# Residuals added by accumulating DMA and three convolution units moved to the second window, in a hybrid encoder block

### What is the reference?

```python
h = rms_norm(x, g_mix_pre)
u = h @ w_mix_in                                  # (4096, 1024) @ (1024, 3072)
y_conv = short_conv_mixer(u[..., :1536], conv_w, g_conv_out)   # B * conv3(C * h), group norm
y_att = diff_attention(u[..., 1536:], lam, g_subln, lambda_init) # 4 heads, 2 maps of 64, ALiBi
mix = concat([y_conv, y_att]) @ w_mix_out
x = x + rms_norm(mix, g_mix_post)                 # first residual: x1
h = rms_norm(x, g_ffn_pre)
f = (silu(g) * v) @ w_ffn_down                    # g, v = split(dwconv3(h @ w_ffn_up) + b), 2816 each
x = x + rms_norm(f, g_ffn_post)                   # second residual: the output
```

### Which lines change?

Three things. (1) Both post norms now multiply by the gain and by the reciprocal root in one VectorE pass; the GpSimd passes, the xr buffers and their loads are gone. The residual is added by a DMA that GpSimd issues with `accum_op=add`: x is added onto `mix` in SBUF, and the normed feed-forward `fb` is added onto x1, which has been stored in the output tensor itself (the scratch x1_s is gone). (2) The last three convolution units stand at the head of window 1 instead of the end of window 0, whose held-back first 12 steps are gone. (3) The tanh of the gate stands at step G + 7 instead of G + 5 (capped by the reuse of its buffers), GpSimd's product at most one step later, and the tail deals out 5 matmuls a step instead of 7. The lambda vectors come as a tensor of their own, and the statistics tiles and ycw lie at other addresses.

```diff
-LAG = 5
-TAIL_RATE = 7
+LAG = 7
+TAIL_RATE = 5
+NCARRY = 3
 def window_products(c):
     if c == 0:
-        for i in range(NCONV + 1):
-            if i < NCONV:
-                out += [("H", i, 0), ("C", i, 0)]
-            if 0 < i < NCONV:
+        for i in range(NCONV - NCARRY):
+            out += [("H", i, 0), ("C", i, 0)]
+            if i > 0:
                 out.append(("B", i - 1, 0))
...
+    if c == 1:
+        for i in range(NCONV - NCARRY, NCONV):
+            out += [("H", i, 0), ("C", i, 0), ("B", i - 1, 0)]
+        out.append(("B", NCONV - 1, 0))
...
-            at, left, count, hold = 0, UNITS[todo[0][0]], 0, 128 + 12 if c == 1 else -1
+            at, left, count, hold = 0, UNITS[todo[0][0]], 0, -1
...
+    def tanh_at(b, j):
+        jj = 22 * b + j + NGB
+        s = due("G", b, j) + LAG
+        return s if jj >= 22 * NCH else min(s, due("G", jj // 22, jj % 22) - 1)
...
         def sp_ycw(e):
                 if b == 0:
-                    yield turn_of(NCONV - 1) + 4
-                    for d in d_yo:
-                        e.wait_ge(d, 16 * NCONV // 4)
+                    yield due("C", NCONV - 1, 0) + 2
+                    e.wait_ge(v_d, v_at("C", NCONV - 1, 0))
+                    for fc in range(4):
+                        e.wait_ge(d_yo[NCW * fc % 4], 16 * (NCW * fc // 4 + 1))
...
         def sp_x1(e):
                     yield due("1", b, 0) + 6 + 2 * i
-                    e.wait_ge(v_x1, 8 * b + 2 * i + 2)
-                    e.dma_start(out=x1_s[:, 2 * i:2 * i + 2, CW * b:CW * b + n], in_=mix[:, 2 * i:2 * i + 2, 0:n]).then_inc(d_x1, 16)
+                    e.wait_ge(d_xa[i], 16 * (b + 1))
+                    e.dma_start(out=yT3[:, 2 * i:2 * i + 2, CW * b:CW * b + n], in_=mix[:, 2 * i:2 * i + 2, 0:n]).then_inc(d_x1, 16)
...
-        def pool_m1(e):
-            for b in range(NCH):
-                for m in range(8):
-                    yield by(due("1", b, 0) + 1 + m, "2", b, 0)
-                    n = chunk_n(b)
-                    if m == 0:
-                        e.wait_ge(a_nr, stat_at("1", b, 0))
-                    e.tensor_tensor(mix[:, m, 0:n], mix[:, m, 0:n], rs[0][:, 0:n], op=ALU.mult).then_inc(l_m1, 1)
+        def pool_xa(e):
+            for b in range(NCH):
+                n = chunk_n(b)
+                for i in range(4):
+                    yield by(due("1", b, 0) + 4 + 2 * i, "2", b, 0)
+                    e.wait_ge(v_x1, 8 * b + 2 * i + 2)
+                    e.dma_start(out=mix[:, 2 * i:2 * i + 2, 0:n], in_=xT3[:, 2 * i:2 * i + 2, CW * b:CW * b + n],
+                                accum_op=ALU.add).then_inc(d_xa[i], 16)
...
+        def pool_out(e):
+            for b in range(NCH):
+                lo = CW * b - 1
+                off = 1 if b == 0 else 0
+                no = ffn_no(b)
+                for i in range(4):
+                    yield due("3", b, 0) + 5 + 4 * i
+                    e.wait_ge(v_y, 8 * b + 2 * i + 2)
+                    if i == 0:
+                        e.wait_ge(d_x1, 64 * (b + 1))
+                    e.dma_start(out=yT3[:, 2 * i:2 * i + 2, lo + off:lo + no], in_=fb[:, 2 * i:2 * i + 2, off:no],
+                                accum_op=ALU.add).then_inc(d_out, 16)
...
         def act_s2(e):
                     yield by(due("1", b, 0) + 4 + m, "2", b, 0) + 1
-                    e.wait_ge(v_x1, 8 * b + m + 1)
+                    if m % 2 == 0:
+                        e.wait_ge(d_xa[m // 2], 16 * (b + 1))
...
         def dve_x1(e):
-                    yield by(due("1", b, 0) + 3 + m, "2", b, 0)
-                    u = x_use(b, m)
-                    e.wait_ge(l_m1, 8 * b + m + 1)
-                    e.wait_ge(d_xr[u % NXR], 16 * (u // NXR + 1))
-                    e.scalar_tensor_tensor(mix[:, m, 0:n], mix[:, m, 0:n], pcol(P_GPOST + m), xr[u % NXR][:, 0:n],
-                                           op0=ALU.mult, op1=ALU.add).then_inc(v_x1, 1)
+                    yield by(due("1", b, 0) + 2 + m, "2", b, 0)
+                    if m == 0:
+                        e.wait_ge(a_nr, stat_at("1", b, 0))
+                    e.scalar_tensor_tensor(mix[:, m, 0:n], mix[:, m, 0:n], pcol(P_GPOST + m), rs[0][:, 0:n],
+                                           op0=ALU.mult, op1=ALU.mult).then_inc(v_x1, 1)
```

More of the change, by code:

```diff
@@ L21 @@
 P_CW, P_GCONV, P_FW, P_FB = 32, 44, 49, 181
[L22 to L27, removed]
+P_GROW = 225
+NPAR = 353
+CB_OD, CB_B64 = 0, 128
+NCB = 256
 CW = 384
@@ L209, in __init__ @@
                     fresh = at == len(todo) or left == UNITS[todo[at][0]]
[L210 to L216, removed]
                     if count >= target or g < hold or s >= 0 and self.q[g] >= CAP and target - count < 40:
@@ L232, in __init__ @@
                         left = UNITS[todo[at][0]] if at < len(todo) else 0
-            assert at == len(todo) and not turns, (c, at, len(todo), turns)
+            assert at == len(todo) , (c, at, len(todo))
         todo = window_products(NCH)
@@ L287, in build_program @@
     par_d = nc.dram_tensor("par", [128, NPAR], F32, kind="ExternalInput").ap()
+    lam_d = nc.dram_tensor("lam", [128, 256], F32, kind="ExternalInput").ap()
     cb_d = nc.dram_tensor("cb", [128, NCB], BF16, kind="ExternalInput").ap()
@@ L333, in build_program @@
     ch = [A.alloc(f"ch{i}", [128, 458], F32) for i in range(2)]
+    OFF_H = A.off
     hsb = [A.alloc(f"hsb{i}", [128, 458], F32) for i in range(2)]
@@ L351, in build_program @@
     lt = A.alloc("lt", [128, 128], F32)
+    lam = A.alloc("lam", [128, 256], F32)
     A.off = OFF_F
@@ L362, in build_program @@
     A.off = OFF_C
+    rs = [A.alloc("rs12", [128, 388], F32), A.alloc("rs3", [128, 388], F32)]
+    rs.insert(0, rs[0])
+    assert A.off <= OFF_H
+    A.off = OFF_H
+    ycw = A.alloc("ycw", [128, 4, CW], BF16)
     wd = [A.alloc(f"wd{i}", [128, 11, 128], BF16) for i in range(NWD)]
-    ycw = A.alloc("ycw", [128, 4, CW], BF16)
     u0 += [A.alloc(f"u0{i}", [128, 388], F32) for i in (1, 2)]
@@ L367, in build_program @@
         r.append(A.alloc(f"{x}2", [128, 388], F32))
[L368 to L372, removed]
     ones_d = cbt[:, CB_OD:CB_OD + 128]
@@ L434, in S @@
             return st.enter_context(nc.semaphore(name))
-        d_par, d_cb, d_tab, d_wout, d_wup, d_wdn = (S(x) for x in ("d_par", "d_cb", "d_tab", "d_wout", "d_wup", "d_wdn"))
+        d_par, d_lam, d_cb, d_tab, d_wout, d_wup, d_wdn = (S(x) for x in ("d_par", "d_lam", "d_cb", "d_tab", "d_wout", "d_wup", "d_wdn"))
         v_lt, v_red, a_le, v_sm, l_one = (S(x) for x in ("v_lt", "v_red", "a_le", "v_sm", "l_one"))
@@ L458, in build_program @@
         d_wd = [S(f"d_wd{i}") for i in range(NWD)]
-        d_xr = [S(f"d_xr{i}") for i in range(NXR)]
         d_yw, d_x1, d_out, d_ya = S("d_yw"), S("d_x1"), S("d_out"), S("d_ya")
-        l_s1, a_s2, l_s3, l_m1, l_m3 = (S(x) for x in ("l_s1", "a_s2", "l_s3", "l_m1", "l_m3"))
+        d_xa = [S(f"d_xa{i}") for i in range(4)]
+        l_s1, a_s2, l_s3 = (S(x) for x in ("l_s1", "a_s2", "l_s3"))
         a_raw, a_mg, v_mu, v_t0, v_t2, a_t, v_gt, l_gu, v_x1, v_h2c, v_h2, v_y = (S(x) for x in (
@@ L545, in sp_ycw @@
                 if b == 0:
-                    yield turn_of(NCONV - 1) + 4
-                    for d in d_yo:
-                        e.wait_ge(d, 16 * NCONV // 4)
+                    yield due("C", NCONV - 1, 0) + 2
+                    e.wait_ge(v_d, v_at("C", NCONV - 1, 0))
+                    for fc in range(4):
+                        e.wait_ge(d_yo[NCW * fc % 4], 16 * (NCW * fc // 4 + 1))
                 else:
                     yield due("M", b - 1, 7)
+                    if b == 1:
+                        for d in d_yo:
+                            e.wait_ge(d, 16 * NCONV // 4)
                     e.wait_ge(p_d, p_at("M", b - 1, 7))
                 e.dma_start(out=ycw[:, :, 0:n], in_=yc_s[:, :, CW * b:CW * b + n]).then_inc(d_yw, 16)
[L554 to L559, removed]
-            for b in range(NCH):
-                for m in range(8):
-                    if x_use(b, m) == u - NXR:
-                        e.wait_ge(v_x1, 8 * b + m + 1)
[L564 to L569, removed]
-                    n = chunk_n(b)
-                    for m in range(8):
-                        u = x_use(b, m)
[L573 to L581, removed]
-                        if m == 0:
[L583 to L586, removed]
         def sp_x1(e):
@@ L610, in sp_program @@
             e.dma_start(out=par[:, :], in_=par_d).then_inc(d_par, 16)
+            e.dma_start(out=lam[:, :], in_=lam_d).then_inc(d_lam, 16)
             e.dma_start(out=tab[:, :], in_=tab_d).then_inc(d_tab, 16)
@@ L623, in sp_program @@
             e.wait_ge(d_qs, 16 * 8)
-            parts = [Feed(f(e)) for f in (sp_qz, sp_ya, sp_yo, sp_ycw, sp_w8, sp_wd, sp_xr, sp_x1, sp_out)]
-            for g in range(ST.n + 200):
+            parts = [Feed(f(e)) for f in (sp_qz, sp_ya, sp_yo, sp_ycw, sp_w8, sp_wd, sp_x1)]
+            for g in range(ST.n + 260):
```

(45 more changed lines are left out.)

17 lines of the change are left out of this document (1 added, 16 removed).

### What did one profiled run look like?

The page is one execution under the profiler, slowest core; times in us unless marked ns, Lnnn a source line. Parts: engine busy times, 40 slices in busy tenths (PEclk is TensorE's granted clock), DMA queues, the critical chain, the costliest instruction groups (busy, mean ns, idle before and its releaser), DMA issues.

```text
span 2878.7 us, 64198 instructions; the slowest of 8 cores (2865.4 to 2878.7 us)
## 1 busy us (share of the span) xinstructions
PE 2493.9 (87%) x19582; PEld 1592.1 (55%) x19582; DVE 1904.9 (66%) x3375; ACT 1877.0 (65%) x2792; POOL 820.4 (28%) x822
## 2 busy tenths in 40 slices
PE   5997988878888889988988998998898998988866
PEld 2443545445565566556655665665665665665544
DVE  3553555547667767767767767767867767768776
ACT  2433555648768768768767767777777777767442
POOL 1333333321133133133132132133133133133242
PEclk9998999989999999999999999999999999999998
DMA  6324433453244344344344344344344344354474
GB/s 163 102 74 69 87 73 85 88 126 105 77 144 135 99 144 138 97 144 130 104 143 127 104 143 122 110 146 128 108 145 129 108 145 128 103 156 140 128 210 143
DMA packets 212166, 349.00 MB, mean 121 GB/s; under 512 B 39776, under 2 KB 105056, under 8 KB 210784
## 3 DMA queue, kind: packets, MB, share of 16 engines
q1 hardware_dynamic: 208672, 319.21, 37.5%
q0 software_dynamic: 3168, 25.69, 5.4%
HBM read 324.36 MB, written 61.34 MB: 134 GB/s over the span
## 4 chain that ended last, share of the span: by engine, by line
PE 52%; DVE 23%; issue 11%; ACT 4%; DMA 4%; POOL 3%; DVEq 1%; SPq 0%; ACTq 0%; POOLq 0%
PE PS L910 10%; PE PS L853 10%; PE PS L841 10%; PE PS L922 6%; PE PS L884 4%; PE PS L897 3%; DVE u L1298 3%; DVE g L1298 2%; PE PS L796 2%; PE PS L798 2%; DVE u L1296 2%; DVE at L1335 2%; PE PS L792 2%; ACT pT L1092 2%; DVE fb L1375 1%
## 5 line engine op out<-in xcount | busy, mean ns | idle before, releaser
L1092 ACT ACTIVATE pT<-PS,tab 128x768 bf16<-128x768 f32 (+1 forms) x1280 | 1099.2, 878 | 238.8 <-PE PS L841 140.3
L910 PE MATMUL PS<-h,w 128*128 128x386 bf16 (+1 forms) x3872 | 781.7, 330 | 68.0 <-DVE fb L1278 28.6
L841 PE MATMUL PS<-qz,kT 128*128 128x384 bf16 (+1 forms) x2816 | 687.7, 327 | 162.4 <-ACT pT L1092 113.5
L853 PE MATMUL PS<-vt,pT 128*128 128x129 bf16 x8192 | 685.8, 222 | 27.3 <-DVE acc L1195 13.9
L853 PEld LDWEIGHTS PS<-vt,pT 128*128 128x128 bf16 x8192 | 576.5, 99 | 216.7 <-issue 51.1
L910 PEld LDWEIGHTS PS<-h,w 128*128 128x128 bf16 x3872 | 383.1, 100 | 330.9 <-issue 111.2
L734 POOL TENSOR_TENSOR u<-g,u 128x384 f32<-128x384 f32 (+1 forms) x242 | 257.3, 1063 | 926.8 <-DVE u L1300 922.2
L922 PE MATMUL PS<-at,wd 128*128 128x384 bf16 (+1 forms) x1936 | 383.0, 323 | 21.8 <-DVE fb L1275 10.5
L841 PEld LDWEIGHTS PS<-qz,kT 128*128 128x128 bf16 x2816 | 218.1, 99 | 219.4 <-issue 203.5
L922 PEld LDWEIGHTS PS<-at,wd 128*128 128x128 bf16 x1936 | 188.2, 98 | 145.1 <-issue 35.5
L1298 DVE SCALAR_TENSOR_TENSOR g<-rg,par,g 128x384 f32<-128x384 f32 (+1 forms) x242 | 177.4, 733 | 115.3 <-ACT g L1033 114.9
(11 more groups left out here) (111 smaller groups left out, 2685.5 us busy)
## 6 DMA issues: line engine op xcount, KB each, us to landing
w<-wup_s SPq DMA_DIRECT2D x484, 256.0 KB, 2.8
wd<-wdn_s SPq DMA_DIRECT2D x176, 352.0 KB, 3.5
w<-wout_s SPq DMA_DIRECT2D x88, 256.0 KB, 2.9
xr<-xT SPq DMA_DIRECT2D x80, 192.0 KB, 3.7
x_s<-mix SPq DMA_DIRECT2D x40, 384.0 KB, 5.2
xt<-xT SPq DMA_DIRECT2D x7, 2048.0 KB, 10.2
xr<-x_s SPq DMA_DIRECT2D x72, 192.0 KB, 2.9
yT<-fb SPq DMA_DIRECT2D x36, 384.0 KB, 3.6
```

The lines of the kernel that those rows point to most:

```text
L841: ins = e.matmul(ps[2 * (DN.pos[g] % 2) + m][:, 0:n], kT[h][:, kb * 128:(kb + 1) * 128], qz[f % 4][:, m, 0:n], start=True, stop=True)
L853: ins = e.matmul(ps[4 + m][:, 129 * s:129 * (s + 1)], pT[g % NPT][:, m, s * 128:(s + 1) * 128], vt[:, kb, h, 0:129], start=(ST.first[g] an ...
L910: ins = e.matmul(o[:, 0:nn], w8[r8 % NW8][:, k, :], h2[:, k, 0:nn], start=(k == 0), stop=(k == 7))
L1092: e.activation(pT[g % NPT][:, :, 0:n], sc_pair(g, n), AF.Exp, bias=tcol(col), scale=0.125).then_inc(a_ex, 1)
```

### How fast was the old version?

| what | value |
|---|---|
| time, median of 3 runs | 2884.83 us |
| the profiled execution: time | 2880.31 us |
| the profiled execution: span of the slowest core (of the others) | 2878.7 us (2865.4 to 2878.2) |
| TensorE busy (PE) | 2493.9 us, 87% |
| VectorE busy (DVE) | 1904.9 us, 66% |
| ScalarE busy (ACT) | 1877.0 us, 65% |
| GpSimd busy (POOL) | 820.4 us, 28% |
| mean granted TensorE clock, core by core | 0.965 to 0.973 |
| chain that ended last: PE, DVE, issue, ACT, DMA, POOL | 52%, 23%, 11%, 4%, 4%, 3% |
| moved by DMA | 349.00 MB, 121 GB/s |

### What did the forecast say?

The prediction took TensorE to bound the kernel wherever attention steps carry enough dense products. It summed 14 + 9 - 15 = 8 us gained, from 2884.8 to 2877 us, range 2850 to 2912.

### Did it help?

New time over old: 1.021, so slower.

The changed kernel took 2942.46 and 2948.58 us in its two undisturbed runs; its time against the kernel before is 1.021, with a 95% interval of 1.0193 to 1.0227. That is about 61 us slower.

What follows compares the result with a forecast made beforehand.

Steps and rivals of the forecast that it cites:

- The failed step: Between statistics 1 and 2, ScalarE's squares wait for the accumulating transfer: 1.3 us more a chunk, 15 us for eleven chunks.
- The transfer's duration: Accumulating transfer of x onto mix: 5 to 8 us, estimated from a 384 KB store of mix landing in 5.2 us.
- the first square: ScalarE's first square of mix, then at 1699.1 us, would start near 1703 to 1705 us; rs is done at 1695.3.
- the old wait: ScalarE already loses 25.2 us in 21 such waits from 1500 to 2640 us, so part is paid today.
- The rival: Each chunk's four pairs block ScalarE for the transfer's whole latency: TensorE loses 55 us, giving 2917 us; slower overall 0.35.
- Carrying the convolution: Three units moved to where the convolution has ended, 550 to 650 us, fill TensorE's idle time and low clock: 14 us gained.
- The rest: Removed xr waits on VectorE (13.3 + 2.7 us), the later tanh and a shorter last norm: 9 us gained.
- The later tanh: The gate's tanh placed later, counted as a gain within the 9 us, with no size of its own.

### Why was the prediction wrong?

The prediction was 8 us of gain, to 2877 us, with a range up to 2912 us. Measured was a loss of about 61 us, to about 2945 us.

**The main cause** is the accumulating transfer of the first residual, at the place where ScalarE waits for it. x is added onto mix by four transfers of 384 KB a chunk, each about 6 us from issue to landing. ScalarE works in order: its squares of mix stand one step behind the issue of these transfers, and the exponentials of the attention stand behind the squares. In the chunk looked at, ScalarE stood 12.3 us in four waits, and TensorE, which needs an exponential before it can go on with scores, stood 4.10, 0.60, 1.15 and 1.64 us behind them. The stretch in which this happens, from the statistic of the first post norm to the statistic of the norm ahead of the feed-forward, grew from 25.4 to 35.8 us, mean of nine chunks; over ten chunks and all cores it grew by 92.6 us, while the rest of the execution became 32 us shorter. With only these squares placed three steps later, all transfers kept, the kernel took 2866 to 2871 us, 77 us less. With the first residual put back to its old form it took about 94 us less, and with its transfer left out 132 us less.

**The failed step** is the price of that wait. The prediction counted 1.3 us more a chunk, 15 us in all, with the reason that part of the wait was paid already. The mechanism was named rightly; the term was too small by a factor of about six (92.6 us in the stretches, about 94 by putting the first residual back). The transfer's duration was estimated at 5 to 8 us and took 6.0; the first square was put at 8 to 10 us behind the end of rs, the reciprocal root that VectorE's pass waits for, and came 9.5 us behind it (1716.75 to 1726.24 us). From there the prediction set the old wait off against the new one, without following the three other pairs of squares and without the clock. Measured over nine chunks, TensorE stood 62.8 us longer in these stretches, 7.0 us a chunk, and was busy 31.0 us longer with the same work, 3.4 us a chunk, because its granted clock was 0.88 on average there instead of 1.00. ScalarE's wait ahead of the squares rose from 60.9 to 144.9 us.

**The rival** that the prediction gave for the slower side, each of a chunk's four pairs of squares blocking ScalarE for a transfer's whole latency, was priced at 5 us a chunk and 2917 us, which lay outside the stated range itself. Its direction and cause held, its condition and its price didn't. Only the first pair waited for nearly a whole transfer (5.59 us), the later ones 1.75 to 2.87 us, since the transfers overlap; even so 10.4 us a chunk were lost. The price left out the clock.

**Carrying the convolution** was put at 14 us gained and is worth about 22, 13 to 32 by the intervals: without it the changed kernel was 0.0078 of 2885 us slower. TensorE's busy time from 550 to 650 us rose from 66.5 to 81.8 us and the clock there from 0.83 to 0.97. The reason was right and the size right or somewhat low.

**The rest**, 9 us for relieved engines, the later tanh and a shorter last norm, came to about 12 us: 10.8 us in the nine later stretches from a statistic ahead of the feed-forward to the next chunk's first statistic, outside the loss, and 1.4 us from the last chunk's first statistic to the end. That the sum is near is luck, for one of its parts had the wrong sign. The later tanh costs: with the old schedule of gate and tail the changed kernel took 13 us less (0.0044), and its nine later stretches were 14.4 us shorter, 11.6 us of it in the eight that end ahead of the tail. It holds the rg buffers (the gate's product, and then its tanh) longer (ScalarE's wait for them was 36.8 us before, 85.3 in the changed kernel, and 32.9 with that schedule put back). Beside that, the rest of the change gained about 25 us in these stretches (1674.9 before, 1649.7 with the old gate schedule). The second residual has 7.9 us of it, by putting it back. Which of the removed passes, buffers and loads gained the other 17 us no run shows; putting the first residual back did not lose them again.

The put-backs one by one give 94 + 13 - 22 - 5, that is 80 us, where 61 were measured. Most of the difference is these 17 us, which no single put-back takes away.

### What carries over to other kernels?

Before an add is given to a transfer, look for who waits for it and what stands behind that waiter in the same stream. An engine that feeds the bottleneck (here ScalarE with the exponentials) should not hold a wait of several microseconds one step behind the issue; here the same wait three steps later turned 2% slower into 0.6% faster. And price a wait by all its occurrences in a chunk and by the clock that TensorE loses behind it (a third of the loss here), not by the first one less what is paid today. When the times of put-backs don't add up, cut the traces at events that all kernels share: here it showed in which stretch each part of the change acts.

### What did the runs show of the hardware?

The accumulating transfer of 384 KB from HBM onto SBUF took a median of 6.0 us from issue to landing (2.8 to 9.5 over all 44, four of which are of 256 KB), and the accumulating store of the same size 6.7 us, where SyncE's plain store from mix took 5.2 us before and 4.4 us after. The issue itself kept GpSimd for 1.26 us, against 0.56 to 0.58 us for its transfers that cast weights, of 256 to 1024 KB. The Trainium skill ("DMA: Bandwidth & Descriptors", section "Anatomy of one DMA — SWDGE (gpsimd) path") gives 2.0 us and the bytes at 436 GB/s for a transfer from GpSimd, an estimate of 2.9 us for this size. The trace has twice that, with the DMA engines busy 71% of the stretch looked at (the window from 1716.8 to 1747.6 us); whether the addition or the company makes the difference was not tried.

In the nine stretches from statistic 1 to statistic 2, of 22 to 28 us each before the change, TensorE's granted clock was 1.00 in every one; the one looked at has waits of 1.36 and 1.55 us for an exponential. In the changed kernel it was 0.82 to 0.95 in the same nine; the one looked at has waits of 1.36, 4.10, 0.60, 1.15 and 1.64 us, and the clock fell behind the one of 4.10.

VectorE's pass over mix took at most 0.62 us whenever GpSimd had no arithmetic running: 610 ns on average for the 41 such passes of the kernel before that the trace lists singly, and the mean of all is 600 ns in the changed kernel, where GpSimd only issues transfers at that time. Passes that ran while GpSimd was at a pass of its own mostly took up to 1.43 us; one took 5.69 us, beside five passes of GpSimd in a row. One chunk of the kernel before shows both; GpSimd is at mix from 1695.44 to 1703.19 us:

```profile
1695.44 7.75 POOL L678 TENSOR_TENSOR mix<-mix,rs 128x384 f32<-128x384 f32 x7 [6.83 <-ACT rs L1059]
1697.94 0.81 DVE L1345 SCALAR_TENSOR_TENSOR mix<-mix,par,xr 128x384 f32<-128x384 f32 x1
1702.26 1.35 DVE L1345 SCALAR_TENSOR_TENSOR mix<-mix,par,xr 128x384 f32<-128x384 f32 x1
1703.99 0.62 DVE L1345 SCALAR_TENSOR_TENSOR mix<-mix,par,xr 128x384 f32<-128x384 f32 x1
```

The operands are of the same size each time, two of them from SBUF. This agrees with the Trainium skill ("GPSIMD Engine Reference", section "Specifications"), which has GpSimd share its SBUF interfaces with VectorE and names VectorE instructions with two SBUF inputs as those that contend.
